# q and 24 gate units among K/V/U steps 33 to 46, entry states on GpSimd, x taken by k tile

## The chip, the cores and the metric

One Trainium2 chip, the same program on its 8 cores; no data passes between them. Each core computes 64 tokens of the prompt (and, for its keys, values and states, all prompt tokens ahead of them, in a window of 512) and one of the eight decoding sequences (4 new tokens). The metric is device time in microseconds of the slowest core. Smaller is better.

## The reference, cut to what matters

One layer of a decoder in float32, run for a prompt of 512 tokens and for 8 sequences of 4 new tokens with 2048 cached ones:

```python
z = rms_norm(x, norm_g) @ w_in                       # 2048 -> u, q, k, v (1024 each), f_logit, two gates (2048 each)
q, k = rms_norm(q per head), rms_norm(k per head); logf = log_sigmoid(f_logit + b_f)
h_t = abar * h_(t-1) + bbar u_t                      # complex, 64 groups x 64 states: an associative scan
y_ssm = gelu(Re(c h) + d u); y_ssm *= sigmoid(y_ssm @ w_glu + b_glu)
y_att = softmax(q k / sqrt(128) + c_q - c_k, causal) @ v     # c = cumulated logf; the sample also over 16 cache pages
merged = sigmoid(gate_ssm) * (y_ssm @ w_br_ssm) + sigmoid(gate_att) * (y_att @ w_br_att)
x = x + merged @ w_out
x = x + (silu(xn @ w_gate) * (xn @ w_up)) @ w_down           # xn = rms_norm(x), width 5632
```

The outputs are y, and for both inputs the new keys, values, logf and last states.

## The kernel before, in words

**Units.** Weights are streamed from HBM in units of 128 x 1024 float32 (512 KB). ScalarE rounds each to fp32r (`hi_to`, L395, the "high part"); VectorE subtracts that from the raw one, in place (`lo_to`, L403, the "low part" or split). TensorE then multiplies high by high, high by low and low by high. A *window* unit (`window_product`, L421) gives K, V or U for all 516 tokens: 48 matmuls, 16 of them (line 427 too) with the low part. A *small* unit (`product`, L406) serves only the core's own 68 tokens: six matmuls of 512 columns (L413, L414, L417). There are 48 window units (24 tiles of 128 channels, two steps each; tiles 0 to 7 are U, 8 to 15 K, 16 to 23 V), 16 q, 64 gate, 8 GLU, 32 branch, 32 output, 176 up and 88 down units: 464 high and low parts.

**Order and slots.** One unit order is shared by all engines. SP issues the loads in that order, each when its raw slot is free (`slot_free` waits until the unit that had the slot is used). ScalarE and VectorE run ahead of PE by the number of high slots. Raw slots: eight up to unit step 23, four up to the gates, then ten. High slots: four up to step 23, two up to the gates, then four. Two of the early four lie where `xo_hi` and `xo_lo` (the own columns of x) are later; four of the last ten raw slots lie in x's window area and open once all K/V/U steps are done. In the order, q stands four at a time behind steps 1 to 4, and all 64 gate units stand behind step 47, in a loop of their own (g = m // 8 is the column group, r = m % 8).

**The K/V/U stage** (steps m = 0 to 47) carries in program order on each engine: the sums of x's squares and `roots` for rstd (steps 0 and 1), the log-forget values, then powers of the state matrix (`build_powers`, alternately GpSimd and VectorE; `turn_powers`, `sum_blocks` on PE from step 6), B u (`bu`, `scale_bu`, steps 24 to 31), `local_states` on VectorE (seven rounds from step 32, two a step), the states that enter blocks of eight tokens (`h_in`, GpSimd, behind `s_loc`) and `add_blocks_of_states` on VectorE (L1715, eight rounds, two a step from step 42). K tiles also take a reciprocal root, V tiles turns and copies.

**The gate stage** does the gate units and beside them the prompt's attention for four pairs of heads (scores, maximum, exp, turn, values, one phase each at fixed r), then the sample's scores from 16 pages of cached keys, gathered by GpSimd (six page buffers, the first gather behind the last K/V/U step and behind `st_own`), and `sum_y`. **Behind it** come GLU with the cached values, both branches, the output projection and the FFN, all small units.

The lines that matter: PE waits and products L406 to L428, `gather` L771, entry states L1715 to L1729, local states L1693 to L1713.

Of the kernel before, what the change touches and what calls it, by code (L numbers as in the profile page):

```python
# [22 lines left out]
P = 128  # L23
# [7 lines left out]
HT = T // 2  # L31
# [22 lines left out]
Q_FROM, Q_EACH = 1, 4  # L54
Q_LAST = Q_FROM + 2 * UD // Q_EACH - 1


def u_win(m):

    return m + Q_EACH * min(max(m - Q_FROM, 0), Q_LAST - Q_FROM + 1)  # L60


def u_q(n):
    return u_win(Q_FROM + n // Q_EACH) + 1 + n % Q_EACH


U_GATE = 2 * UD + N_WIN * UW
U_GLU = U_GATE + N_GATES * UD
# [11 lines left out]
U_LATE = u_win(HS_STEP)  # L80
# [14 lines left out]
CQ_TILE = 20  # L95
XO_TILE = 20
Y_STEP = 54
# [10 lines left out]
def slots(phases):  # L108

    slot, before, last = [], [], {}  # L110
    for first, end, own in zip((0, U_LATE, U_GATE), (U_LATE, U_GATE, N_UNITS), phases):
        for n in range(first, end):
            s = own[(n - first) % len(own)]
            slot.append(s)
            before.append(last.get(s))
            last[s] = n
    return slot, before


def units_ahead(before):  # L120

    first = [U_GATE - 1 if b is None and n >= U_GATE else -1 if b is None else b for n, b in enumerate(before)]
# [21 lines left out]
def build(nc, a):  # L144
# [29 lines left out]
    ring_r, ring_h = len(RAW_SLOTS[1]), len(HI_SLOTS[1])  # L174
# [85 lines left out]
    q_nat = at("q_nat", [OWN, D_SSM], F32, o_a)  # L260
    q_sq = at("q_sq", [OWN, D_SSM], F32, o_a + 4 * D_SSM)
# [22 lines left out]
    h_mix = at("h_mix", [P, 2, 2, STILES, SCAN], F32, o_w)  # L284
# [6 lines left out]
    gates = in_x("gates", [OWN, 2 * D_MODEL])  # L291
# [37 lines left out]
    in_f = Area(o_x, o_ring_x)  # L329
# [3 lines left out]
    x2_g = in_f("x2_g", [P, KD, OWN])  # L333
# [11 lines left out]
    hi_at = [o_ring + (ring_r + i) * SLOT for i in range(ring_h)] + [o_xo, o_xo + SLOT, o_w, o_w + SLOT]  # L345
# [3 lines left out]
    in_window, over_mix = raw_at[10:], hi_at[4:]  # L349
    raw_slot, raw_before = slots(RAW_SLOTS)  # L350
    hi_slot, hi_before = slots(HI_SLOTS)
# [11 lines left out]
    def slot_free(eng, n, before, offset):  # L363
# [3 lines left out]
        elif n >= U_GATE:  # L367
            eng.wait_ge(s_bu, KH)
            if offset in over_mix:
                eng.wait_ge(s_scan, 1)  # L370
            if offset in in_window:
                eng.wait_ge(s_used, U_GATE - 1)
                eng.wait_ge(s_xo, 2)
# [47 lines left out]
    def window_product(pe, n, bank, s):  # L421
# [3 lines left out]
        def part(w, x, kt, first, last):  # L425
            for half in range(2):
                mm = pe.matmul(ps[:, bank + half, 0:HT], w[:, kt * P:(kt + 1) * P],  # L427
                               x[:, s * KW + kt, half * HT:(half + 1) * HT], start=first, stop=last)  # L428
# [3 lines left out]
        for kt in range(KW):  # L432
            part(whi, xn_hi, kt, s == 0 and kt == 0, False)
            part(whi, xn_lo, kt, False, False)
        pe.wait_ge(s_lo, n + 1)
# [63 lines left out]

    def up_bank(t):  # L500
# [9 lines left out]
    s_loc, s_hcar = sem("local_states_ready"), sem("states_in_blocks")  # L510
# [52 lines left out]
    with nc.Block() as block:  # L563

        @block.sync
        def _(sp):

            sp.dma_start(vecs[:, :], a["vecs"]).then_inc(s_in, 16)
            sp.dma_start(w_f[:, :, :], a["w_f"]).then_inc(s_in, 16)
            sp.dma_start(sel_f[:, :], a["sel_f"]).then_inc(s_in, 16)  # L570
            for c in range(4):
                sp.dma_start(x_raw[:, 4 * c:4 * c + 4, :], a["x_t"][:, 4 * c:4 * c + 4, :]).then_inc(s_x[c], 16)
                if c == 0:
                    sp.dma_start(disc[:, 0:3, :], a["ssm"]).then_inc(s_disc, 16)
                if c == 1:
                    load(sp, u_win(0), a["w_kvu"][0])
            load(sp, u_win(1), a["w_kvu"][1])
            for m in range(1, N_WIN * UW):
# [8 lines left out]
                if m > 1:  # L587
                    load(sp, u_win(m), a["w_kvu"][m])
# [4 lines left out]
                if Q_FROM <= m <= Q_LAST:  # L593
# [1548 lines left out]
```

## Time and profile before

| | us |
|---|---|
| median of 3 runs | 1141.35 (1141.12 to 1141.72) |
| the profiled execution, its own time | 1141.73 |
| its span, slowest core | 1139.9 (others from 1137.1) |
| PE, VectorE, ScalarE, GpSimd busy | 1036.6, 854.1, 603.8, 203.3 |
| read from HBM | 268.4 MB |
| last K/V/U product ends, first gate product starts | 426, 433.2 |

A timeline row has start, duration, engine, line, operation, output and inputs, and in brackets the idle time of the engine before it and what ended that. Consecutive like instructions are merged (x4). Matmuls overlap, so the time of a group on PE is read from one start to another start. The rows of a table by stretch give, in this order, the stretch, its length, the busy time (and instructions) of PE, PE's weight loads, VectorE, ScalarE and GpSimd, then the granted clock as a share of 2.4 GHz, the DMA share and GB/s.

### The profile page before, as it was taken

The numbers are of one execution on the slowest core, as the hardware profiler recorded it, in microseconds if no ns is written. First come the engines' busy times: TensorE is split into PE (matmuls) and PEld (weight loads), VectorE is DVE, ScalarE is ACT, GpSimd is POOL, SyncE is SP. The second block draws the span as 40 slices with busy tenths as digits, with TensorE's granted clock in tenths as the row PEclk, the third lists the DMA queues.
The fourth block names the chain that finished last, engine by engine and source line by source line (L and its number), as shares of the span: only waits on it lengthen the run. The fifth ranks groups of instructions, "written<-read, shape, count | busy, mean of one in ns | idle before, by whom it ended". The sixth has DMA issues, their size and how long they took to land.

```text
span 1139.9 us, 16016 instructions; the slowest of 8 cores (1137.1 to 1139.9 us)
## 1 busy us (share of the span) xinstructions
PE 1036.6 (91%) x6196; PEld 700.7 (61%) x6196; DVE 854.1 (75%) x1165; ACT 603.8 (53%) x722; POOL 203.3 (18%) x381
## 2 busy tenths in 40 slices
PE   4788999899996987899977899899999999999998
PEld 3577999899996984455444555454544444444444
DVE  5489677656799497777564698887878877777776
ACT  5354333331211214775484576876667766666665
POOL 1379444020082603003313000000000000000000
PEclk9889999999998998999999999999999999999999
DMA  9546213112221319989999999999999999999996
GB/s 275 156 125 189 71 42 112 56 66 75 75 75 50 96 60 304 328 264 317 324 320 333 292 336 324 329 329 328 333 325 327 328 331 328 328 329 331 327 322 238
DMA packets 75452, 270.64 MB, mean 237 GB/s; under 512 B 10140, under 2 KB 10308, under 8 KB 74540
## 3 DMA queue, kind: packets, MB, share of 16 engines
q1 hardware_dynamic: 68976, 251.12, 68.3%
q0 software_dynamic: 5248, 18.22, 5.1%
q8 instruction: 49, 0.80, 0.3%
q10 hardware_dynamic: 1152, 0.28, 0.1%
q14 instruction: 27, 0.22, 0.1%
HBM read 268.40 MB, written 1.18 MB: 236 GB/s over the span
## 4 chain that ended last, share of the span: by engine, by line
PE 40%; DMA 34%; DVE 18%; ACT 4%; issue 3%; POOL 0%; SPq 0%; DVEq 0%; ACTq 0%; POOLq 0%
PE ps L427 17%; DMA w_raw<-w_up 16%; DMA w_raw<-w_down 8%; DVE w_lo L403 7%; PE ps L417 7%; PE ps L413 5%; PE ps L414 5%; ACT w_hi L395 3%; DMA w_raw<-w_gate 3%; DMA page<-cache_v,idx 3%; DMA w_raw<-w_glu 2%; DVE h_mix L1704 1%; PE ps L1116 1%; DVE h_mix L1722 1%; DMA w_raw<-w_out 1%
## 5 line engine op out<-in xcount | busy, mean ns | idle before, releaser
L403 DVE TENSOR_TENSOR w_lo<-w_raw,w_hi 128x1024 fp32r<-128x1024 f32 x464 | 564.6, 1228 | 242.5 <-ACT w_hi L395 233.7
L395 ACT ACTIVATE w_hi<-w_raw 128x1024 fp32r<-128x1024 f32 x464 | 488.3, 1058 | 456.5 <-PE ps L427 193.0
L427 PE MATMUL ps<-xn_hi,w_hi 128*128 128x258 f32 x768 | 164.8, 297 | 6.6 <-ACT w_hi L395 6.6
L427 PE MATMUL ps<-xn_lo,w_hi 128*128 128x258 f32 x768 | 159.7, 290 | 0.0
L413 PE MATMUL ps<-w_hi,x_hi 128*68 128x512 f32 x352 | 140.5, 399 | 4.8 <-ACT w_hi L395 4.2
L414 PE MATMUL ps<-w_hi,x_lo 128*68 128x512 f32 x352 | 138.4, 393 | 0.0
L427 PEld LDWEIGHTS ps<-xn_hi,w_hi 128*128 128x128 f32 x768 | 125.5, 198 | 9.4 <-issue 8.3
L427 PEld LDWEIGHTS ps<-xn_lo,w_hi 128*128 128x128 f32 x768 | 124.0, 197 | 0.0
L417 PE MATMUL ps<-w_lo,x_hi 128*68 128x512 f32 x352 | 115.9, 410 | 6.2 <-DVE w_lo L403 1.1
L427 PE MATMUL ps<-xn_hi,w_lo 128*128 128x258 f32 x768 | 104.2, 290 | 12.6 <-DVE w_lo L403 12.6
L427 PEld LDWEIGHTS ps<-xn_hi,w_lo 128*128 128x128 f32 x768 | 99.4, 196 | 13.3 <-DVE w_lo L403 13.3
L417 PEld LDWEIGHTS ps<-w_lo,x_hi 128*68 128x68 f32 x352 | 39.5, 138 | 67.3 <-DVE w_lo L403 57.3
L413 PEld LDWEIGHTS ps<-w_hi,x_hi 128*68 128x68 f32 x352 | 48.5, 138 | 50.8 <-ACT w_hi L395 21.1
L413 PE MATMUL ps<-w_hi,h_hi 128*68 128x512 f32 x176 | 70.3, 399 | 1.1 <-ACT w_hi L395 0.7
L414 PE MATMUL ps<-w_hi,h_lo 128*68 128x512 f32 x176 | 69.3, 394 | 0.0
L414 PEld LDWEIGHTS ps<-w_hi,x_lo 128*68 128x68 f32 x352 | 48.6, 138 | 26.2
L413 PE MATMUL ps<-w_hi,xo_hi 128*68 128x512 f32 x128 | 53.5, 418 | 11.9 <-DVE stage L1683 7.0
L417 PE MATMUL ps<-w_lo,h_hi 128*68 128x512 f32 x176 | 57.8, 410 | 3.1
L414 PE MATMUL ps<-w_hi,xo_lo 128*68 128x512 f32 x128 | 51.5, 403 | 0.0
L417 PE MATMUL ps<-w_lo,xo_hi 128*68 128x512 f32 x128 | 41.2, 404 | 1.2 <-DVE w_lo L403 0.3
L417 PEld LDWEIGHTS ps<-w_lo,h_hi 128*68 128x68 f32 x176 | 19.6, 138 | 34.2 <-DVE w_lo L403 31.0
L413 PEld LDWEIGHTS ps<-w_hi,h_hi 128*68 128x68 f32 x176 | 24.2, 137 | 26.3 <-ACT w_hi L395 8.5
(400 smaller groups left out, 1236.8 us busy)
## 6 DMA issues: line engine op xcount, KB each, us to landing
w_raw<-w_up SPq DMA_DIRECT2D x176, 512.0 KB, 12.7
w_raw<-w_down SPq DMA_DIRECT2D x88, 512.0 KB, 12.9
w_raw<-w_gate SPq DMA_DIRECT2D x64, 512.0 KB, 12.4
w_raw<-w_kvu SPq DMA_DIRECT2D x48, 512.0 KB, 4.0
w_raw<-w_out SPq DMA_DIRECT2D x32, 512.0 KB, 8.5
w_raw<-w_q SPq DMA_DIRECT2D x16, 512.0 KB, 8.5
w_raw<-w_br_ssm SPq DMA_DIRECT2D x16, 512.0 KB, 15.9
w_raw<-w_br_att SPq DMA_DIRECT2D x16, 512.0 KB, 7.0
```

Source lines behind the costliest of these rows:

```text
L395: act.activation(w_hi[hi_slot[n]][:, :], w_raw[s][:, :], ACT.Copy).then_inc(s_hi, 1)
L403: eng.tensor_tensor(w_lo[s][:, :], w_raw[s][:, :], w_hi[hi_slot[n]][:, :].bitcast(F32), ALU.subtract)\
L413: pe.matmul(out, hi(KU * j + kt), whi[:, cols], start=j == 0 and kt == 0, stop=False)
L414: pe.matmul(out, lo(KU * j + kt), whi[:, cols], start=False, stop=False)
L417: mm = pe.matmul(out, hi(KU * j + kt), wlo[:, kt * NT:(kt + 1) * NT], start=False, stop=j == units - 1 and kt == KU - 1)
L427: mm = pe.matmul(ps[:, bank + half, 0:HT], w[:, kt * P:(kt + 1) * P], x[:, s * KW + kt, half * HT:(half + 1) * HT], start=first, stop=last)
L1116: mm = pe.matmul(ps[:, 5, m * 16 * BLOCKS:(m + 1) * 16 * BLOCKS], pw_nat[:, w % 2, s, g, :, :].rearrange("p c n -> p (c n)"), u_nat[:, w / ...
L1704: dve.also(eng.tensor_tensor(h_mix[:, f, c, :, :], at[0][:, c, :, :], a_bar[:, f, :].unsqueeze(2).broadcast_to([P, STILES, SCAN]), ALU.mult))
L1722: dve.also(eng.tensor_tensor(h_mix[:, f, c, :, :], h_in[:, c, :, :], a_j[f], ALU.mult))
```

## The change

The order of units becomes a list. Behind each of steps 33 to 36 stand three q units, behind step 37 the last four; behind each of steps 39 to 46 three gate units, 24 in all (column groups 0 to 2); 40 gate units remain behind step 47. The early ones take x's own columns from the window itself; their sums lie in banks 4 and 5. Four high slots last to step 46, where the xo copies now are; raw slots are eight to step 24, four to step 33, six to the remaining gates, then ten. The entry states leave VectorE; GpSimd does them in five operations a round behind the c_q product of step 40, and `st_own` and all gathers stay behind them. `local_states` does one round a step from step 33. Powers, B u and their loads move one or two steps. The remaining gates carry the attention in phases of four units instead of eight, the sample's scores one page a unit from the 20th, `sum_y` from the 30th. At the start, x's first quarter is the first load, ScalarE and VectorE alternate weights and x, PE waits for x tile by tile, and the square sums stand inside steps 1 and 2. The table of gates is split in two tensors, one over the powers' area.

```diff
-Q_FROM, Q_EACH = 1, 4
+Q_STEPS, G_STEPS = (33, 34, 35, 36, 37), tuple(range(39, 47))
+Q_LAST, SMALL = Q_STEPS[-1], 3
+G_EARLY = SMALL * len(G_STEPS)
-RAW_SLOTS = (0, 1, 2, 3, 4, 5, 6, 7), (0, 1, 2, 3), (8, 9, 0, 1, 2, 10, 11, 12, 13, 3)
+RAW_SLOTS = (0, 1, 2, 3, 4, 5, 6, 7), (0, 1, 2, 3), (1, 2, 3, 0, 8, 9), (2, 3, 0, 8, 9, 10, 11, 12, 13, 1)
 HI_SLOTS = (0, 1, 2, 3), (0, 1), (0, 1, 4, 5)
-HS_STEP = 23
+HS_STEP = 24
+XO_STEP = 46
+RAW_PHASES = u_win(HS_STEP), u_win(Q_STEPS[0]), U_REST
+HI_PHASES = u_win(XO_STEP) + 1, U_REST
-TURN_STEP = 6
-Q_TURN_STEP = 5
+TURN_STEP = 7
+Q_TURN_STEP = 38
-B_STEP, C_STEP = 20, 27
-BU_STEP = 24
-LOCAL_STEP = 32
+B_STEP, C_STEP = 22, 29
+BU_STEP = 25
+LOCAL_STEP = 33
-MIX_STEP = 42
-Y_STEP = 54
+CQ_STEP = 40
+Y_STEP = 30
+DEC_STEP = 20
...
@@ GpSimd, behind h_in, c_t and k_out
-            pool.sem_inc(s_hcar, 1)
+            pool.wait_ge(s_cq, 1)
+            own = blocks_of(slice(0, STILES))
+            for j in range(SCAN):
+                a_j = [a_low[:, c, :, SCAN - 1 - j].unsqueeze(1).unsqueeze(3).broadcast_to([P, 2, STILES, SCAN])
+                       for c in range(2)]
+                step(pool, pool.tensor_tensor(h_mix[:, :, :, :], h_in[:, :, :, :], a_j[0], ALU.mult))
+                step(pool, pool.tensor_tensor(own[:, :, :, :, j], own[:, :, :, :, j], h_mix[:, :, :, :], ALU.add))
+                step(pool, pool.tensor_tensor(h_mix[:, :, :, :], h_in[:, :, :, :], a_j[1], ALU.mult))
+                step.also(pool.tensor_tensor(own[:, 0, :, :, j], own[:, 0, :, :, j], h_mix[:, 1, :, :], ALU.subtract))
+                step(pool, pool.tensor_tensor(own[:, 1, :, :, j], own[:, 1, :, :, j], h_mix[:, 0, :, :], ALU.add))
+            pool.sem_inc(s_scan, 1)
-            pool.wait_ge(s_scan, 1)
-            pool.wait_ge(s_used, U_GATE)
+            pool.wait_ge(s_used, U_REST)
+            pool.wait_ge(s_xo, 2)
...
@@ ScalarE, the start
             window_hi(0)
+            hi_to(act, u_win(0))
             window_hi(1)
-            hi_to(act, u_win(0))
             squares(0)
             window_hi(2)
+            hi_to(act, u_win(1))
             window_hi(3)
-            hi_to(act, u_win(1))
             squares(1)
+            hi_to(act, u_win(2))
+            squares(2)
+            hi_to(act, first_ahead)
+            squares(3)
...
+            act.wait_ge(s_ang, 1)
+            act.activation(disc[:, 6, :], disc[:, 4, :], ACT.Sin).then_inc(s_trig, 1)
...
@@ ScalarE, in the steps
+                for kind, n, u in small_behind(m):
+                    hi_to(act, ahead[u])
+                    if kind == "gate" and n % UD == UD - 1:
+                        early_gate(n // UD, u)
...
+                if m == XO_STEP:
+                    act.wait_ge(s_used, HI_PHASES[0])
+                    act.activation(xo_hi[:, :, :], xn_hi[:, :, PAST:T].bitcast(F32), ACT.Copy).then_inc(s_xo, 1)
+                    act.activation(xo_lo[:, :, :], xn_lo[:, :, PAST:T].bitcast(F32), ACT.Copy).then_inc(s_xo, 1)
...
@@ PE, window_product with fresh x (steps 0 and 1)
+            if kt == KW // 2 and at_half:
+                at_half()
+            if fresh:
+                pe.wait_ge(s_xhi, s * KW + kt + 1)
...
@@ PE, in the steps
+                for kind, k, u in small_behind(m):
+                    t, j = divmod(k, UD)
+                    if k == 0:
+                        pe.wait_ge(*((s_hin, KH) if kind == "q" else (s_qt, 2)))
+                    elif kind == "gate" and j == 0:
+                        pe.wait_ge(*((s_cqc, 1) if t == 1 else (s_gate, t - 1)))
+                    product(pe, u, 4 + t % 2, own(xn_hi), own(xn_lo), j, UD)
...
@@ PE, the remaining gates
-                if r == 5 and 1 <= g <= 4:
-                    prompt_turn(g - 1)
+                pr = k // 4 - 1
+                if k % 4 == 2 and 0 <= pr < 4:
+                    prompt_turn(pr)
+                if k % 4 == 3 and pr + 1 < 4:
+                    prompt_scores(pr + 1)
+                if k % 4 == 3 and 0 <= pr < 4:
+                    prompt_values(pr)
+                if 0 <= k - DEC_STEP < N_PAGES:
+                    decode_scores(k - DEC_STEP)
...
@@ VectorE
-                if m == MIX_STEP:
-                    eng.wait_ge(s_hcar, 1)
-                for j in range(2 * (m - MIX_STEP), 2 * (m - MIX_STEP) + 2):
-                    if 0 <= j < SCAN:
-                        add_blocks_of_states(j)
+                if 0 <= m - LOCAL_STEP < SCAN - 1:
+                    local_states(m - LOCAL_STEP + 1)
...
+                    else:
+                        eng.wait_ge(s_const, 64)
+                        eng.wait_ge(s_scan, 1)
```

## Rows read from the trace of the kernel before

**Rows 1.** The page's second part: rate of all transfers in 40 slices
```profile
GB/s 275 156 125 189 71 42 112 56 66 75 75 75 50 96 60 304 328 264 317 324 320 333 292 336 324 329 329 328 333 325 327 328 331 328 328 329 331 327 322 238
```

**Rows 2.** Busy time by stretch: each engine, granted clock, DMA share, GB/s
```profile
126.60:433.20 306.60, 280.58 (x2226) 276.84 (x2225) 232.34 (x458) 78.81 (x152) 100.33 (x231) 0.97 0.24 75
433.20:552.00 118.80, 113.82 (x682) 64.46 (x683) 83.37 (x90) 75.34 (x78) 20.94 (x18) 0.97 0.97 309
552.00:1139.90 587.90, 547.28 (x2631) 281.46 (x2619) 452.42 (x429) 394.91 (x419) 20.54 (x16) 1.00 0.98 322
490.00:510.00 20.00, 20.00 (x107) 11.66 (x105) 13.74 (x16) 16.13 (x18) 0.94 (x1) 1.00 0.87 253
700.00:1120.00 420.00, 403.81 (x1623) 200.45 (x1622) 334.62 (x299) 290.46 (x296) 0.00 (x0) 1.00 1.00 329
```

**Rows 3.** PE's timeline with waits: three of six, a low part, q's turn
```profile
110.78 0.71 PE L1191 MATMUL ps<-ident,q_nat 68*128 68x68 f32 x8 [1.84 <-DVEq L1695]
...
218.30 1.10 PE L1245 MATMUL ps<-stage,ones 128*128 128x258 f32 x2 [3.64 <-DVE u_nat L1782]
...
347.68 3.81 PE L427 MATMUL ps<-xn_hi,w_lo 128*128 128x258 f32 x16 [7.86 <-DVE w_lo L403]
...
366.14 2.08 PE L427 MATMUL ps<-xn_hi,w_lo 128*128 128x258 f32 x16
...
433.24 0.69 PE L413 MATMUL ps<-w_hi,xo_hi 128*68 128x512 f32 x1 [7.04 <-DVE stage L1683]
```

**Rows 4.** PE's timeline from the first to behind the last of four q units
```profile
97.00 0.39 PE L413 MATMUL ps<-w_hi,xn_hi 128*68 128x512 f32 x1
...
102.55 0.60 PE L1210 MATMUL ps<-ident,stage 128*112 128x128 f32 x4
```

**Rows 5.** Timelines of ScalarE, VectorE and GpSimd in the start
```profile
16.36 1.04 ACT L395 ACTIVATE w_hi<-w_raw 128x1024 fp32r<-128x1024 f32 x1
...
44.80 0.18 DVE L1510 TENSOR_TENSOR disc<-disc 128x32 f32<-128x32 f32 x1
...
61.73 0.24 POOL L638 TENSOR_TENSOR a_bar<-disc 128x32 f32<-128x32 f32 x1 [16.39 <-ACT disc L875]
...
113.16 0.23 POOL L484 COPY a_low<-pw 128x64 f32<-128x64 f32 x1
126.02 0.10 POOL L468 MEMSET pw<- 128x4 f32 x1 [12.62 <-PE ps L1102]
...
140.87 0.24 POOL L484 COPY a_low<-pw 128x64 f32<-128x64 f32 x1
```

**Rows 6.** VectorE's timeline: k's root, local states, a split, entry states
```profile
342.32 3.38 DVE L1802 RECIPROCAL k_root<-k_root 128x516 f32<-128x516 f32 x1
...
352.28 2.33 DVE L1704 TENSOR_TENSOR h_mix<-hs,a_bar 128x256 f32<-128x256 f32 x4
...
357.03 1.23 DVE L403 TENSOR_TENSOR w_lo<-w_raw,w_hi 128x1024 fp32r<-128x1024 f32 x1
...
398.61 1.43 DVE L1722 TENSOR_TENSOR h_mix<-h_in,a_low 128x256 f32<-128x256 f32 x4
```

**Rows 7.** The page's sixth part: loads of window weights, us from issue to landing
```profile
w_raw<-w_kvu SPq DMA_DIRECT2D x48, 512.0 KB, 4.0
```

**Rows 8.** GpSimd's timeline: squares, two stretched operations, h_in, c_t, k_out
```profile
9.87 2.05 POOL L632 TENSOR_TENSOR sq_pool<-x_raw 128x516 f32<-128x516 f32 x2 [7.30 <-DMA x_raw<-x_t]
...
76.59 1.25 POOL L659 TENSOR_TENSOR disc<-a_pow 128x32 f32<-128x32 f32 x1
...
111.09 2.01 POOL L483 TENSOR_TENSOR pw<-pw_t 128x192 f32<-128x192 f32 x1
...
363.75 0.39 POOL L759 COPY h_in<-h_run 128x32 f32<-128x32 f32 x2 [22.39 <-DVEq L1771]
...
387.69 3.49 POOL L769 TENSOR_SCALAR c_t<-c_t 128x1024 f32<-128x1024 f32 x1 [0.20 <-POOL h_in L764]
391.13 0.93 POOL L780 DMA_DIRECT2D k_out<-k_t  x1
```

More of the change, by code:

```diff
@@ L53, with unit_order, small_behind @@
 N_WIN, N_GATES, N_GLU, N_BR, N_OUT, N_FFN, N_DOWN = 24, 8, 2, 4, 4, 11, 4
-Q_FROM, Q_EACH = 1, 4
-Q_LAST = Q_FROM + 2 * UD // Q_EACH - 1
-def u_win(m):
[L60 to L68, printed above, removed]
+Q_STEPS, G_STEPS = (33, 34, 35, 36, 37), tuple(range(39, 47))
+Q_LAST, SMALL = Q_STEPS[-1], 3
+G_EARLY = SMALL * len(G_STEPS)
+def unit_order():
+    order, q, g = [], 0, 0
+    for m in range(N_WIN * UW):
+        order.append(("win", m))
+        if m in Q_STEPS:
+            n = 2 * UD - q if m == Q_LAST else SMALL
+            order += [("q", q + k) for k in range(n)]
+            q += n
+        if m in G_STEPS:
+            order += [("gate", g + k) for k in range(SMALL)]
+            g += SMALL
+    return order
+ORDER = unit_order()
+PLACE = {unit: n for n, unit in enumerate(ORDER)}
+def u_win(m):
+    return PLACE["win", m]
+def small_behind(m):
+    end = u_win(m + 1) if m + 1 < N_WIN * UW else len(ORDER)
+    return [(*ORDER[u], u) for u in range(u_win(m) + 1, end)]
+U_REST = len(ORDER)
+U_GLU = U_REST + N_GATES * UD - G_EARLY
 U_BRS = U_GLU + N_GLU * UH
@@ L105, with slots @@
 ROWS = 32 * 4
-def slots(phases):
+def slots(phases, starts):
     slot, before, last = [], [], {}
-    for first, end, own in zip((0, U_LATE, U_GATE), (U_LATE, U_GATE, N_UNITS), phases):
+    for first, end, own in zip((0, *starts), (*starts, N_UNITS), phases):
         for n in range(first, end):
@@ L120, in units_ahead @@
 def units_ahead(before):
-    first = [U_GATE - 1 if b is None and n >= U_GATE else -1 if b is None else b for n, b in enumerate(before)]
+    first = [U_REST - 1 if b is None and n >= U_REST else -1 if b is None else b for n, b in enumerate(before)]
     ahead, k = [], -1
@@ L427, in part @@
                 mm = pe.matmul(ps[:, bank + half, 0:HT], w[:, kt * P:(kt + 1) * P],
-                               x[:, s * KW + kt, half * HT:(half + 1) * HT], start=first, stop=last)
+                               x[:, s * KW + kt, half * HT:(half + 1) * HT], start=first, stop=last,
+                               skip_group_check=fresh)
             return mm
@@ L1743, in _ @@
                     window_tile(i)
-                if Q_FROM <= m <= Q_LAST:
-                    for n in range(Q_EACH):
-                        lo_to(eng, ahead[u_win(m) + 1 + n])
+                for kind, n, u in small_behind(m):
+                    lo_to(eng, ahead[u])
                 if m == 2:
@@ L1858, in _ @@
+                gr, p = divmod(k - DEC_STEP + 2, 4)
+                if p == 0 and 0 <= gr < DEC_GROUPS:
                     if gr:
```

410 lines of the change are left out of this document (193 added, 217 removed).

## The prediction

> **What bounds the kernel now.** I read the page's 40 slices first. The first 15 slices move 42 to 189 GB/s apart from the very first (275), the later ones 264 to 333 [rows 1]. So there are two halves with different limits. The table by stretch [rows 2] gives their borders. From 433.2 us to the end the DMA share is 0.97 and 0.98, and from 700 to 1120 us it is 1.00 at 329 GB/s: this half ends when the last weight has landed, and TensorE, though 93 to 96% busy, follows the transfers. From 126.6 to 433.2 us the DMA share is 0.24 and PE is busy 280.6 of 306.6 us: here TensorE is the bound, and where it idles, the timeline names VectorE: six waits, 3.64, 2.74, 7.86, 2.88, 1.90 and 7.04 us, 26.1 in all, three of them shown [rows 3]. After such a gap the first matmuls run at half the clock: the low part of a window takes 3.81 us behind the gap of 7.86 us, and 2.08 us without one [rows 3], 1.7 more. For the gaps that end at 218, 258, 348 and 358 us that is about 7 us. The start, up to 126.6 us, is a chain of loads, splits, square sums and GpSimd's powers.
>
> The reader is to see one thing: transfers are the price of the second half, matmuls that of the middle, and the first half has bandwidth to spare. A gate unit is 512 KB, so it costs 0.524 MB / 329 GB/s = 1.59 us of the second half [rows 2]. On PE the four q units between 97.00 and 102.55 us take 5.55 us, 1.39 each [rows 4]. A small unit moved ahead of 433 us therefore changes 1.59 us of transfer for at most 1.39 us of PE time.
>
> **The change part by part.** Times are against the profiled execution: 1141.73 us, span 1139.9, the rest 1.8 us; the median of the runs is 1141.35, 0.4 below. By the same tables:
>
> *1. The tail loses 24 gate units.* 24 x 1.59 = 38.2 us of transfer, if the queue stays as full as now. The four window-area slots, the pages and x_own are as many as before, so the other transfers are the same.
>
> *2. Sixteen q units leave the start.* They take 16 x 1.39 = 22.2 us of PE there and come back at steps 33 to 37 for the same. What else stands on the start's path? Step 0 began at 17.55, released by the high part of its weights at 16.36, which stood behind eight conversions of x [rows 5]. Now x's first quarter is the first transfer, the conversion needs four tiles only and the table is loaded ahead: I put step 0 at 13. Steps 1 and 2 then wait for x's last quarter and for the square sums, for which GpSimd's squares take 2.05 us a pair [rows 8]: I estimate step 2 at 37, 3.4 us for the sums inserted in it, rstd and the first tile's copy finished at 56, and a wait of 3 us for that in front of step 4. Four steps of 5.8 us (a window has 48 matmuls, of which the 16 low ones take 2.08 [rows 3]) and the small turns end step 7 at about 83.
>
> Next is GpSimd's chain: it began at 61.73, released by ScalarE's sine, and its first powers were ready at 113.4 [rows 5], 51.7 us. Sine and magnitude come earlier now; the magnitude decides, behind x's last low parts (26), angles (29 instructions), a split (1.2) and itself (22 instructions), all at about 0.22 us from one to the next (0.18 us each [rows 5]): about 40. 40 + 51.7 = 92. But the next build of powers took 126.02 to 141.1 = 15.1 us [rows 5], and the one inside the 51.7 ran beside a row of q splits, its operations stretched up to 2.01 us [rows 8]; the q splits go. So the powers are ready between 83 and 92, and I take 88: PE waits some 5 us behind step 7, and step 8 starts at 89. It started at 126.6. Gain 37.6, of which 22.2 are q's: net 15.4. Both ends (step 8 at 84 and at 97) stay for the range. The sum_blocks and the DVE builds one step later keep their distance to this.
>
> *3. Steps 8 to 47.* Before: 306.6 us. Added: 40 small units x 1.39 = 55.6. Gone: 26.1 us of gaps and 7 us of slow matmuls behind them = 33.1, each with its reason. The gap at 218 went with a powers build just ahead of the u copy; builds move one step. That at 258 waited for the decay at the same step; bu moves one step. Those at 348 and 358 are two local_states a step; now it is one. Those of 423 and 433 are the entry states, about 4 us each (1.43 for the first four of their eight operations [rows 6]) and two a step; DVE loses these altogether.
>
> New gaps. VectorE in steps 33 to 39: one split of 1.23, three small ones 3.7, one local_states 4.75 (352.28 to 357.03 [rows 6]), and a share of k's root (3.38 [rows 6] and a product) or of the V copies: 10.3 to 15 us against PE's 5.8 + 4.2 + 0.4 = 10.4. DVE is thus level, with four high slots holding one window and three small units = 10 us of lead, so single steps over 10 us are covered. The exception is q's norm, which one window covers but for 1.84 us [rows 3]; with DVE fuller I put 3 us. The last three gate units and step 47 have two high slots; a split pair of 1.04 [rows 5] + 1.23 behind a unit of 1.39 costs about 1 us each, 3 us; the handover to the xo copies 1 us; for a slow clock behind these and an overrun of DVE 3 us. Together 10. Below, they could be 3; above, if DVE's overrun in steps 33 to 39 isn't covered (85 us of DVE against 70 of PE), 20.
> 306.6 + 55.6 - 33.1 + 10 = 339, so the first remaining gate unit starts at 89 + 339 = 428 against 433.2: 5.2 us earlier.
>
> The other engines: the splits on ScalarE are 4 x 1.04 = 4.2 us a step, covered by PE's 10.4. SP's queue gets 2 MB per step, 2.1/10.4 = 200 GB/s, under 329; a refill has six slots' lead with a window of 5.8 us in it against a landing of 4.0 [rows 7]. SP's loads of b_t and c_t keep their order. Cover lost there would show as splits waiting for w_q.
>
> *4. Entry states on GpSimd.* 24 operations of 512 elements and 16 of 256. The nearest row is its square of 516 elements, 1.02 us each (2.05 for two [rows 8]), nothing else being near. The other end: c_t's 1024 elements in 3.49 [rows 8] makes 1.75 for 512, and GpSimd is held up beside splits: an operation of 32 elements takes 0.24 us alone [rows 5] and 1.25 beside L403, and one of 192 took 2.01 [rows 8]. So 24 x 1.1 + 16 x 0.6 = 36 us at least, 24 x 2.2 + 16 x 1.6 = 78 at most; I take 60, as half of DVE's time is splits. The start: s_loc (about 80 us after step 33), h_in 23.7 us (363.75 to 387.5), c_t 3.5 and the issue of k_out 0.9 [rows 8]; so 108, and the end 144 to 186 after step 33, 168 likely, while the tail starts at 155. First to wait for it is decay_4 at the 18th remaining unit, 40 us into the tail, then page 0 at the 20th, since all gathers stand behind it on POOL's queue. 13 us late is hidden: until then the ring of ten slots takes the bandwidth. Cost 0; at 186 a few us.
>
> *5. Gate stage with the attention at four-unit steps.* Before, 64 units in 118.8 us, PE busy 113.8, DMA 0.97 [rows 2]. It is close to both bounds: at 490 to 510 us PE is 100% busy and the rate falls to 253 GB/s [rows 2], which loses 20 x (1 - 253/329) = 4.6 us. 64 x 1.39 = 89 of it are gates, about 25 the attention. Now 40 x 1.39 + 25 = 81 us of PE against (40 + 16 - 5 already there) x 1.59 = 81 of DMA: the same balance, a shorter cover. The exp waits for the max 5.5 us of PE work instead of 11. I add 3 us, with -2 and +10 as ends.
>
> **Sum.** 1141.7 - 38.2 (tail) - 5.2 (first half) + 3 (gate stage) = **1101.3 us**.
>
> **The rivals.** *A, GpSimd holds up VectorE.* In the rows GpSimd is the one that waits: splits stay at 1.22 to 1.23 while it stretches fivefold [rows 6, 8]. Were it the other way, each of four splits a step would wait up to one operation of 1.1 to 1.75 us: DVE 5.7 + 4 x 1.5 = 11.7 us a step against PE's 10.1, 1.6 x 7 steps = 11 us, and the same in the first 13 us of the tail: about 1114.
> The Trainium skill, "SBUF — State Buffer", section "Who interferes with whom", says that a VectorE instruction with two SBUF inputs and a GpSimd one that reads SBUF exclude each other, and whichever came first holds the ports to its end. By that rule, A; this trace shows only the one direction.
> *B, the gate stage becomes PE's.* For it: 100% at 490 to 510. Then its 24 units are worth 33.4 rather than 38.2, and the short chain stalls 1 us at each of four pairs and four groups: 5 + 8, less the 3 booked: about 1111.
> *C, the start gains more.* The powers free of splits at 83, few gaps in steps 33 to 47, no stage loss: -5, -7, -3: about 1087.
> *D, slower than before: the entry states end too late.* Place: decay_4, whose wait stands ahead of all splits on DVE. It is reached 40 us into the tail; every us that they end after that stops the splits, PE and, the ring being full, the transfers. 1101 + x > 1141 needs an end 80 us into the tail, that is 235 - 108 = 127 us for the 40 operations or 3.2 us each, where the longest row under 1024 elements is 2.01. From that point it decides: at 3.4 us each, 136 us, it is about 1150. Against it every row.
> *E, the change doesn't do what it says:* the second half still ends with the same transfers because the moved loads are issued no earlier. The first half's DMA share of 0.24 speaks against it. About 1140.
>
> **The numbers.** Forecast 0.60, A 0.13, B 0.12, C 0.10, D 0.03, E 0.02. The range goes from C to above A with start and gaps at their high ends: 1086 to 1121. A difference under 0.2% (2.3 us) can't be told from none; faster 0.95, within 0.02, slower 0.03.
>
> **What would show it.** The tail's start near 428 and 329 GB/s from there; step 8 near 89, released by GpSimd's powers; no PE gap above 3 us in steps 33 to 47 but q's turn; entry states ending 0 to 30 us into the tail, splits at 1.23 beside them. It is wrong if the tail starts after 440, if PE waits for splits in steps 33 to 46, or if the rate stays below 310 for most of the gate stage.

## The result: 8 us faster, not 40

The changed kernel takes 1133.49 us (median of 5 runs, 1132.05 to 1134.67) against 1141.35 us. The ratio is 0.9922, with a 95% interval of 0.9903 to 0.9941. On a second chip it was 0.9899 [0.9847, 0.9952]. The forecast was 1101.3 us with a range of 1086 to 1121, so both missed. Of 40 us forecast, 8 to 12 came. Here and below, times and ratios leave out the runs in which a die ran long at a lower granted clock, but on the first two chips of the experiments 11 of the 19 remaining runs of the kernel before still had a die near 0.95 and took about 1140 us instead of 1130, which can make the ratios there, the 0.9899 too, 0.004 to 0.006 too low.

The profiled run took 1134.67 us, its span 1132.3 (core 4, the slowest; the others from 1119.7). The page's rates of all transfers in 40 slices, to set against [rows 1]:

```profile
GB/s 271 142 78 57 57 124 27 85 57 73 189 200 140 188 209 236 181 281 241 329 315 331 273 337 322 331 324 332 326 321 334 327 324 333 324 332 324 332 331 224
```

Slices 11 to 16 (283 to 453 us) now move 140 to 236 GB/s, as meant: weights of the later half are fetched there. But slices 17 to 19 (453 to 538 us) have 181, 281 and 241, below the 329 of the tail. Before, slices 16 to 39 lay between 264 and 336. The table by stretch, with the columns of [rows 2]:

```profile
86.00:442.70 356.70, 339.54 (x2485) 311.27 (x2483) 264.56 (x452) 125.15 (x201) 139.54 (x251) 0.98 0.40 122
208.80:350.00 141.20, 127.03 (x877) 113.13 (x875) 107.75 (x142) 40.50 (x44) 33.16 (x63) 0.98 0.43 133
442.70:559.30 116.60, 95.60 (x747) 54.45 (x746) 79.75 (x89) 58.95 (x63) 59.82 (x46) 0.96 0.79 255
...
460.00:480.00 20.00, 11.68 (x50) 6.75 (x50) 13.33 (x14) 10.17 (x13) 17.96 (x16) 0.83 0.34 117
500.00:520.00 20.00, 16.63 (x114) 10.16 (x112) 9.11 (x10) 9.00 (x10) 2.45 (x2) 0.91 0.46 137
...
702.60:1120.00 417.40, 399.69 (x1607) 198.66 (x1605) 330.72 (x295) 288.29 (x292) 0.00 (x0) 1.00 1.00 328
```

442.7 is the first remaining gate product, 559.3 the last gate product (the GLU's first comes at 560.9), 702.6 the first of the FFN. The last row is as before (1.00, 329 GB/s): nothing was lost behind 702. The loss is in the rows above it. In the gate stage the DMA share is 0.79 where it was 0.97 [rows 2], and PE idles 21 of 116.6 us. The mean of the eight cores shows the same by stage (the forecast's 89 and 428 are of the slowest core, which stood 1.3 us behind the mean at the gate stage before):

| us, mean of 8 cores | before | forecast | after |
|---|---|---|---|
| step 8 starts (slowest core) | 126.6 | 89 | 86.0 |
| first remaining gate product | 431.9 | 428 | 440.3 |
| from the first remaining gate product to the FFN's first | 278.7 | 243.5 | 260.3 |
| from the FFN's first product to the end of the span | 428.3 | 428.3 | 425.7 |
| slowest core behind the mean | 1.0 | 1.0 | 6.0 |

The forecast of 243.5 is 278.7 - 38.2 + 3. The misses are 12.3, 16.8, -2.6 and 5.0 us: 31.5 together, and with the 1.3 of the slowest core 32.8, by which the span is longer than forecast. The timelines show what stands in them. ScalarE's timeline, high parts of window weights, made in steps 26 to 30:

```profile
225.82 1.06 ACT L419 ACTIVATE w_hi<-w_raw 128x1024 fp32r<-128x1024 f32 x1 [5.03 <-DMA w_raw<-w_kvu]
...
242.83 1.06 ACT L419 ACTIVATE w_hi<-w_raw 128x1024 fp32r<-128x1024 f32 x1 [9.94 <-DMA w_raw<-w_kvu]
...
258.62 1.06 ACT L419 ACTIVATE w_hi<-w_raw 128x1024 fp32r<-128x1024 f32 x1 [7.09 <-DMA w_raw<-w_kvu]
```

PE's timeline, the wait for GpSimd's powers ahead of step 8, one for VectorE's scaling of B u, and three in the gate stage:

```profile
84.93 1.10 PE L1163 MATMUL ps<-ident,pw 128*112 128x128 f32 x4 [4.40 <-POOLq L728]
...
231.07 2.18 PE L1191 MATMUL ps<-uz,b_t 128*128 128x272 f32 x4 [3.06 <-DVEq L1725]
...
466.54 1.11 PE L1337 MATMUL ps<-ident,prob 128*128 128x128 f32 x4 [8.27 <-DVE prob L1900]
...
481.59 0.66 PE L1337 MATMUL ps<-ident,prob 128*128 128x128 f32 x4 [3.37 <-DVE prob L1900]
...
493.74 0.66 PE L1337 MATMUL ps<-ident,prob 128*128 128x128 f32 x4 [1.95 <-DVE prob L1900]
```

PE waits 17.0 us in 4 for the normalised probabilities, where the forecast had 3 for the whole short chain. VectorE's timeline just ahead of the longest of these waits:

```profile
443.73 6.57 DVE L427 TENSOR_TENSOR w_lo<-w_raw,w_hi 128x1024 fp32r<-128x1024 f32 x3 [0.39 <-ACT w_hi L419]
450.22 0.68 DVE L1731 COPY v_nat<-ps 128x512 f32<-128x512 f32 x1
...
460.33 0.15 DVE L1915 TENSOR_SCALAR stat<-stat 128x1 f32<-128x1 f32 x1
460.63 4.57 DVE L427 TENSOR_TENSOR w_lo<-w_raw,w_hi 128x1024 fp32r<-128x1024 f32 x2
465.12 0.15 DVE L1899 RECIPROCAL stat<-stat 128x1 f32<-128x1 f32 x1
465.30 1.18 DVE L1900 TENSOR_SCALAR prob<-prob,stat 128x512 f32<-128x512 f32 x1
```

A split takes 2.2 us here instead of 1.23 [rows 6]. The max is ready at 460.5; two such splits stand between it and the product that PE waits for. GpSimd's timeline: the first two operations of eight rounds of additions, and the first page read behind the last of them.

```profile
407.42 1.22 POOL L815 TENSOR_TENSOR h_mix<-h_in,a_low 128x512 f32<-128x512 f32 x1
408.71 2.50 POOL L816 TENSOR_TENSOR hs<-hs,h_mix 128x512 f32<-128x512 f32 x1
...
478.04 1.05 POOL L826 DMA_INDIRECT page<-cache_k,idx  x1 [0.30 <-issue]
```

### The profile page after: what moved, and what is told of

It is laid out like the page before. It is cut to its first block, busy times and chain, and to the rows that moved or that the text cites. A ratio compares the mean times of both kernels' runs of the same rounds, so it can differ in the third digit from the quotient of the medians.

```text
span 1132.3 us, 15992 instructions; the slowest of 8 cores (1119.7 to 1132.3 us)
## 1 busy us (share of the span) xinstructions
PE 1032.1 (91%) x6196; PEld 699.4 (62%) x6196; DVE 845.8 (75%) x1101; ACT 601.0 (53%) x720; POOL 260.9 (23%) x421
## 4 chain that ended last, share of the span: by engine, by line
PE 37%; DMA 35%; DVE 16%; ACT 4%; POOL 3%; issue 3%; SPq 1%; DVEq 0%; POOLq 0%; ACTq 0%
PE ps L451 15%; DMA w_raw<-w_up 15%; DMA w_raw<-w_down 9%; DVE w_lo L427 9%; PE ps L441 6%; PE ps L437 5%; PE ps L438 5%; ACT w_hi L419 4%; DMA page<-cache_v,idx 3%; DMA w_raw<-w_glu 2%; DMA page<-cache_k,idx 2%; DMA x_raw<-x_t 2%; PE ps L1177 1%; DMA w_raw<-w_out 1%; DVE h_loc L1775 1%
## 5 line engine op out<-in xcount | busy, mean ns | idle before, releaser
L427 DVE TENSOR_TENSOR w_lo<-w_raw,w_hi 128x1024 fp32r<-128x1024 f32 x464 | 583.2, 1267 | 243.8 <-ACT w_hi L419 232.1
L451 PE MATMUL ps<-xn_hi,w_lo 128*128 128x258 f32 x768 | 101.4, 285 | 1.4 <-DVE w_lo L427 1.4
L451 PEld LDWEIGHTS ps<-xn_hi,w_lo 128*128 128x128 f32 x768 | 96.8, 191 | 2.1 <-DVE w_lo L427 1.6
L437 PE MATMUL ps<-w_hi,xn_hi 128*68 128x512 f32 x80 | 32.2, 402 | 2.3 <-DVEq L1725 2.3
L437 PE MATMUL ps<-w_hi,xo_hi 128*68 128x512 f32 x80 | 34.1, 427 | 0.0
L438 PEld LDWEIGHTS ps<-w_hi,h_lo 128*68 128x68 f32 x176 | 24.3, 138 | 13.2
```

The lines of the kernel that those rows point to most:

```text
L427: eng.tensor_tensor(w_lo[s][:, :], w_raw[s][:, :], w_hi[hi_slot[n]][:, :].bitcast(F32), ALU.subtract)\
L437: pe.matmul(out, hi(KU * j + kt), whi[:, cols], start=j == 0 and kt == 0, stop=False)
L438: pe.matmul(out, lo(KU * j + kt), whi[:, cols], start=False, stop=False)
```

## The experiments

From these rows came a theory of three causes. **Slots:** with four high slots in steps 24 to 32, where there are also only four raw ones, a load is issued when its unit is four ahead, lands late, and VectorE's scaling of B u stands behind its split. **Additions:** GpSimd's entry states stretch VectorE's splits, and the page reads stand behind them. **Cadence:** in phases of four units prompt attention is too short a chain for VectorE's queue. The rival was that the tail had no room anyway, so that anything recovered is given back in it.

Twelve kernels ran, four at a time on one chip each with the kernel before beside them (medians 1137.9, 1136.3 and 1143.8 us), so that across chips their ratios to it are what is compared. The changed kernel itself ran again on the second chip alone; what a single edit gains on the first or third is therefore read from ratios and stage starts of different chips. Kernels of one chip are best compared by their medians. The time and the ratio are given for each; "gate" is the mean start of the first remaining gate product, "to FFN" the mean time from there to the FFN's first product.

### First chip: the three causes one by one, and together

*Two high slots in steps 24 to 32.*

```diff
-HI_SLOTS = (0, 1, 2, 3), (0, 1), (0, 1, 4, 5)
+HI_SLOTS = (0, 1, 2, 3), (0, 1), (0, 1, 2, 3), (0, 1), (0, 1, 4, 5)
...
-HI_PHASES = u_win(XO_STEP) + 1, U_REST
+HI_PHASES = u_win(HS_STEP), u_win(Q_STEPS[0]), u_win(XO_STEP) + 1, U_REST
...
```

> Changed kernel, but with two high slots instead of four for steps 24 to 32 (four again from step 33). Theory L (loads): with four raw and four high slots the split of unit m+4 waits for a load that is issued only when unit m is used; VectorE's own work of step m (scale_bu) stands behind it and PE's next bu waits 5.8 us in five places, plus the slow clock behind them. With two high slots those waits go: about 8 us less, 1125.5. Rival: the waits of bu come from VectorE's own load there (k's root 3.4 us a tile), and fewer high slots only lose lead: 1133 to 1138.

Measured: 1115.61 us, 0.9809 [0.9751, 0.9867]; gate 430.4, to FFN 256.6. The high parts made from 208 to 350 us, this kernel:

```profile
L419 ACT ACTIVATE w_hi<-w_raw 128x1024 fp32r<-128x1024 f32 x37 | 39.0, 1060 | 78.6 <-PE ps L451 59.6 <-DMA w_raw<-w_q 9.6 <-DMA w_raw<-w_gate 5.4
```

Its row by stretch:

```profile
208.80:350.00 141.20, 135.44 (x956) 121.78 (x955) 120.57 (x163) 46.87 (x51) 31.36 (x62) 0.99 0.44 147
```

The same group in the changed kernel:

```profile
L419 ACT ACTIVATE w_hi<-w_raw 128x1024 fp32r<-128x1024 f32 x31 | 32.9, 1062 | 88.2 <-DMA w_raw<-w_kvu 40.6 <-DMA w_raw<-w_q 25.0 <-PE ps L451 14.7
```

ScalarE now waits for PE's products, which give slots free, and no longer for loads of w_kvu (40.6 us before); PE does 956 matmuls in the stretch where it did 877. The gate stage starts 10 us earlier (430.4 against 440.3, means of eight cores).

*The additions left out* (the five operations of the loop over `SCAN`; the states of own blocks then lack the entry states).

> Changed kernel with the entry states left out altogether (the states that the prompt's blocks start from are not added, so y of the prompt and its last states are not the reference's); GpSimd raises its signal at once and goes on to the gathers. Theory G (GpSimd's adds hold up splits and delay the cache pages): splits at the tail's start fall from 2.0 to 1.23 us, page gathers start with the tail, the stretch 460 to 480 us at 112 to 122 GB/s fills: about 12 us less, 1121. Rival C (the four-unit cadence of the attention is what stalls PE): 0 to 3 us less, 1131.

Measured: 1119.39 us, 0.9844 [0.9791, 0.9897]; gate 439.5, to FFN 250.3. VectorE's groups from 407 to 477 us, the changed kernel:

```profile
L427 DVE TENSOR_TENSOR w_lo<-w_raw,w_hi 128x1024 fp32r<-128x1024 f32 x24 | 46.5, 1965 | 15.0 <-ACT w_hi L419 14.6
L1731 DVE COPY v_nat<-ps 128x512 f32<-128x512 f32 x4 | 2.7, 678 | 0.0
...
L1914 DVE TENSOR_REDUCE stat<-prob 128x1 f32<-128x512 f32 x2 | 1.4, 686 | 0.1
...
L1900 DVE TENSOR_SCALAR prob<-prob,stat 128x512 f32<-128x512 f32 x1 | 1.2, 1183 | 0.0
```

The same without the additions:

```profile
L427 DVE TENSOR_TENSOR w_lo<-w_raw,w_hi 128x1024 fp32r<-128x1024 f32 x25 | 30.1, 1221 | 27.7 <-ACT w_hi L419 27.5
L1723 DVE COPY v_nat<-ps 128x512 f32<-128x512 f32 x4 | 2.7, 682 | 0.0
...
L1906 DVE TENSOR_REDUCE stat<-prob 128x1 f32<-128x512 f32 x2 | 1.4, 686 | 0.1
...
L1892 DVE TENSOR_SCALAR prob<-prob,stat 128x512 f32<-128x512 f32 x2 | 1.0, 486 | 0.1
```

Beside GpSimd's additions a split takes 1965 instead of 1221 ns and the scaling of the probabilities 1183 instead of 486, while a copy out of PSUM (678 and 682) and a reduction (686 and 686) stay as they are. The Trainium skill, "SBUF — State Buffer", section "Who interferes with whom", says which these are: a VectorE instruction with two inputs in SBUF, or one such as tensor_scalar in a mode that takes both ports, excludes a GpSimd one that reads SBUF, and whichever was first holds the shared pair to its end; a reduction, or one with at most one SBUF input outside those modes, does not. By that rule, the trace agrees in all four rows. Yet the longest wait in the gate stage only fell from 8.3 to 4.3 us, and PE still waited 12.9 us in 4 for the probabilities: the larger part of it isn't the additions'. The edit takes away two things at once, the stretched splits and the late page reads, and its gain is that of both.

*Two phases of lag in prompt attention:* turn and values of a pair come two units later, so that they fall into the second phase of four units behind the scores, no longer the first.

```diff
-                pr = k // 4 - 1
-                if k % 4 == 2 and 0 <= pr < 4:
+                pr = k // 4 - 2
+                if k % 4 == 0 and 0 <= pr < 4:
                     prompt_turn(pr)
...
-                if k % 4 == 3 and 0 <= pr < 4:
+                if k % 4 == 1 and 0 <= pr < 4:
                     prompt_values(pr)
...
```

> Changed kernel with the turn of the probabilities and the values two units later in each group of four (turn at the 8th instead of the 6th unit, values at the 9th instead of the 7th); scores, exp and everything else as they were. Theory C (cadence): PE's four waits for the probabilities, 17 us, fall under 4: 8 to 13 us less, 1122 to 1125. Theory G (the adds): only the three later waits of 8.7 us in all go, the first is made by the stretched splits: about 5 us less, 1128. If transfers set the stage anyway: 1133.

Measured: 1115.12 us, 0.9813 [0.9763, 0.9864]; gate 437.5, to FFN 249.0. PE's waits from 430 to 560 us in this kernel, in total, times, longest, and below it the first in the changed one:

```profile
PE ps L1346 <- DVE prob_t L1905: 6.9, 3, 4.4
PE ps L1337 <- DVE prob L1900: 3.1, 1, 3.1
```

```profile
PE ps L1337 <- DVE prob L1900: 17.0, 4, 8.3
```

17.0 us became 3.1, and 6.9 new ones stand at the values, which wait for VectorE's copy. From the first remaining gate product to the FFN it is 249.0 us where the changed kernel had 260.3 and 258.0, and the kernel with the high slots alone, on this chip, 256.6.

*All three.*

> The three edits together (two high slots in steps 24 to 32, entry states left out, turn and values two units later). If L, G and C each own their part: the sum, about 1103, which is where the prediction was (1101). Rival: the gate stage is then bound by the six page buffers, which let transfers idle until the 20th unit: about 1112.

Measured: 1100.39 us, 0.9686 [0.9636, 0.9736]; gate 430.3, to FFN 243.8. The forecast's 1101.3 of 1141.35 is 0.965: 0.4% off by this ratio, and up to 1% off, since the ratios of this chip can be too low. The stretch to the FFN, 243.8, is its 243.5. Each single edit of this chip stays at 1115.1 us or more. So the tail had the room: the rival falls. But this kernel leaves the additions out, and is not the one that was forecast.

### Second chip: which of them pays in a whole kernel, and what the idea is worth

*The changed kernel again.*

> The changed kernel as it is, once more, on the chip of this batch, so that the others can be set against it as well as against the kernel before. All theories: ratio to before 0.990 to 0.994, as in its first measurement (0.9922); if it came out near 0.983 instead, the single edits tried earlier (0.981, 0.984, 0.981) would have brought next to nothing and the theory of three causes falls.

Measured: 1124.05 us, 0.9899 [0.9847, 0.9952]; gate 440.3, to FFN 258.0.

*Two high slots and the lag together, additions on GpSimd.*

> Two of the three edits together: two high slots again in steps 24 to 32 and from 33 on, and prompt attention with one phase of four units more lag. The entry states stay on GpSimd, the computation is whole. Theory of three separate causes (slots, GpSimd's additions, cadence): slots and cadence lie in different stages, so their gains add: 0.9922 minus 0.0113 minus 0.0109, about 0.970, 1107 us; the remaining gate stage still shows the stretched splits and the page reads standing behind the additions. Rival (the tail's transfers only wait elsewhere, an earlier start is given back in the gate stage): not below 0.978.

Measured: 1107.32 us, 0.9757 [0.9705, 0.9809], and 0.9773 [0.9752, 0.9794] on the third chip; gate 430.1 and 431.6, to FFN 248.4 and 252.6. This lies between the theory's 0.970 and the rival's 0.978. From 0.9899, the changed kernel on this chip, the two single gains of 0.011 counted from 0.9922 would be 0.009 each and give 0.972, inside the first interval, but below that of the third chip (0.9752 to 0.9794). On the second chip alone the two edits take 16.7 us off the changed kernel (1124.05 to 1107.32). That they add in full is not shown.

*And the additions on VectorE,* two rounds behind each of steps 43 to 46.

```diff
...
+                if m == MIX_STEP:
+                    eng.wait_ge(s_hcar, 1)
+                for j in range(2 * (m - MIX_STEP), 2 * (m - MIX_STEP) + 2):
+                    if 0 <= j < SCAN:
+                        add_blocks_of_states(j)
...
```

> As the one before, but the eight rounds of additions are done by VectorE, two at a time behind steps 43 to 46, in the same five operations; GpSimd only waits for them before it reads pages. The computation is whole. Theory that it is GpSimd running beside VectorE that stretches the splits and holds back the page reads: the first page is read when the remaining gate units begin, the splits stay near 1.23 us, gate stage 100 to 105 us, ratio 0.966 to 0.970. Rival (VectorE has no room behind steps 43 to 46, where three early gate units also want splits: 40 operations of about 0.6 us are 24 us in 37 us): steps 43 to 47 lengthen by 8 us or more and the ratio is 0.973 or above.

Measured: 1113.44 us, 0.9811 [0.9759, 0.9864]; gate 442.0, to FFN 244.3. The splits are back at 1221 ns and the gate stage is 4 us shorter, but steps 43 to 47 are 12 us longer. VectorE's groups from 407 to 477 us:

```profile
L428 DVE TENSOR_TENSOR w_lo<-w_raw,w_hi 128x1024 fp32r<-128x1024 f32 x23 | 27.2, 1221 | 5.5 <-ACT w_hi L420 5.3
L1786 DVE TENSOR_TENSOR hs<-hs,h_mix 128x512 f32<-128x512 f32 x6 | 7.1, 1176 | 0.2
```

VectorE's idle time ahead of its splits is 5.5 us where it was 14.7 without this edit, and PE waits once 6.3 us for a split: VectorE has no room there. The rival was right. By the medians of this chip, 1107.3 and 1113.4 us (1103.6 to 1109.4 and 1112.5 to 1116.2), GpSimd is the better place for them, for all that it slows VectorE.

*All three edits, but no gate unit ahead of step 47* (additions left out as in the third).

```diff
-Q_STEPS, G_STEPS = (33, 34, 35, 36, 37), tuple(range(39, 47))
+Q_STEPS, G_STEPS = (33, 34, 35, 36, 37), ()
...
```

Two waits that hung on the early units move with them.

> The kernel with all three edits, its additions left out, and all 64 gate units behind step 47 again, none behind steps 39 to 46. It prices the idea of the change by itself against 0.9686. By the prediction's terms: the first half loses 24 units of PE work (about 29 us), and the DMA-bound tail gains 24 units of 1.59 us (38 us), so 0.9686 plus 9/1138, about 0.977. Rival (the units behind steps 39 to 46 bring nothing, since the tail isn't bound by transfers where they leave it): 0.9686 or less. Rival (they bring all 38 us): 1.002.

Measured: 1110.49 us, 0.9779 [0.9728, 0.9831]; gate 405.2, to FFN 279.9. Against the kernel with all three edits the 24 early units cost 430.3 - 405.2 = 25.1 us of the first half, 1.05 each, and save 279.9 - 243.8 = 36.1 us of the second, 1.50 each (forecast: 1.39 and 1.59). Net 11.0 us by the traces, 10.6 by the ratios, on two chips. This is what the early gates by themselves are worth; the rest of the gain of that kernel comes from start and middle, and from the additions that it leaves out.

### Third chip: how the causes work

*High slots and lag again:* 

> Two high slots in steps 24 to 32 and from 33 on, and two phases of lag in prompt attention, once more and on the chip of this batch, as the one that the next two are set against. Expected 0.973 to 0.979 of the kernel before (0.9757 the first time).

Its numbers stand with its first run above.

*The changed kernel, with the scaling of B u ahead of the split in VectorE's queue.*

```diff
+                if 0 <= m - BU_STEP < KH:
+                    scale_bu(m - BU_STEP)
                 lo_to(eng, ahead[u_win(m)])
...
-                if 0 <= m - BU_STEP < KH:
-                    scale_bu(m - BU_STEP)
```

> The changed kernel with its four high slots, and one thing moved: in steps 25 to 32 VectorE scales the finished state inputs ahead of the low split of that step, not behind it. If the loss of steps 24 to 32 is only that this scaling stands in VectorE's queue behind a split that waits for a late load, the waits for it (17 us with two high slots undone nowhere) vanish as with two high slots: remaining gate units begin near 430, ratio 0.979 to 0.983. Rival, that the late splits themselves hold the products (four slots of each kind, so a load is issued when its unit is four ahead and a high copy that is made four ahead brings nothing): the waits move to the splits and the ratio stays at 0.989 to 0.993.

Measured: 1129.05 us, 0.9871 [0.9845, 0.9898]; gate 435.2, to FFN 262.5. It lies between the two expectations. The gate stage starts 5 us earlier than in the changed kernel on other chips (440.3) and 3.6 later than with two high slots on this one (431.6): half, or somewhat more, of the ten us that two high slots give. PE's waits for this scaling fell from 4.9 and 5.8 us (cores 0 and 4) to 1.5 and 1.2; with those at the q products, the mean of the eight cores is 6.8 us in the changed kernel, 2.2 here and 1.2 with two high slots. But ScalarE still waits for loads. The high parts from 208 to 350 us:

```profile
L419 ACT ACTIVATE w_hi<-w_raw 128x1024 fp32r<-128x1024 f32 x33 | 35.1, 1062 | 85.9 <-DMA w_raw<-w_kvu 37.7 <-DMA w_raw<-w_q 26.8 <-PE ps L451 15.7
```

So the queue order is about one half of that cause; how the late loads themselves cost the other 4 to 5 us was not shown.

*The first six page reads between rounds four and five of the additions* (slots and lag as above).

```diff
             for j in range(SCAN):
+                if j == 4:
+                    pool.wait_ge(s_used, U_REST)
+                    pool.wait_ge(s_xo, 2)
+                    for i in range(CACHE):
+                        gather(i)
...
```

> Two high slots and two phases of lag, and GpSimd issues the first six page reads between the fourth and the fifth round of its additions, as soon as the window's products are done, not behind the eighth. Theory that the transfers lose 15 to 20 us between 450 and 470 because the reads stand behind the additions: the DMA engines are busy there (0.15 before), and 6 pages of 1.59 us, up to 9 us, are saved: ratio 0.969 to 0.973. Rival, that the stage is set by TensorE's waits for prompt attention and by the stretched splits, and the page reads fit in later: no gain, or the additions end 6 to 10 us later and hold up what reads the states: 0.975 to 0.979.

Measured: 1114.61 us, 0.9748 [0.9726, 0.9769]; gate 430.8, to FFN 249.4. Two slices of 10 us by stretch, this kernel, and behind them the same of the one without the edit:

```profile
460.00:470.00 10.00, 8.73 (x30) 6.21 (x32) 5.08 (x6) 2.87 (x5) 9.61 (x7) 0.54 0.74 281
...
490.00:500.00 10.00, 10.00 (x57) 6.06 (x56) 5.69 (x8) 4.04 (x4) 1.10 (x1) 0.84 0.46 170
```

```profile
460.00:470.00 10.00, 4.80 (x19) 3.55 (x18) 9.37 (x10) 2.83 (x4) 9.69 (x6) 0.52 0.17 53
...
490.00:500.00 10.00, 8.78 (x50) 6.00 (x49) 6.32 (x10) 6.67 (x8) 0.00 (x0) 1.00 0.91 337
```

The page reads fill the gap at 460, and it opens again at 490. PE's longest wait, for the copied probabilities, is 8.2 us here and 5.2 in the trace without the edit. The gain is 2.9 us by the ratio and 2.3 by the medians (1113.5 to 1115.0 against 1116.7 to 1117.8 us): less than the theory's, and the rival holds for the most part. That it is PE's queue that paces the stage is what the next edit tests.

*As that one, and the values one unit later.*

```diff
-                if k % 4 == 1 and 0 <= pr < 4:
+                if k % 4 == 2 and 0 <= pr < 4:
                     prompt_values(pr)
```

> As the one before, and TensorE's product with the values comes one gate unit later, so that the copy of the turned probabilities has two units instead of one. The waits for that copy (5.7 us in 2) go: 2 to 5 us below the one before if the remaining gate stage is still set by TensorE's queue, nothing if it is set by transfers by then.

Measured: 1108.06 us, 0.9686 [0.9664, 0.9708]; gate 430.9, to FFN 242.8. 7 us less than without the last edit, where 2 to 5 were expected. The waits for the copy were to go; of 10.7 us in 3 one of 5.6 us is left. By stretch, 433 to 550 and 500 to 520 us:

```profile
433.00:550.00 117.00, 105.62 (x804) 60.37 (x802) 83.22 (x97) 69.29 (x75) 56.86 (x46) 0.96 0.93 294
...
500.00:520.00 20.00, 20.00 (x253) 11.20 (x246) 13.68 (x15) 11.18 (x12) 8.82 (x9) 1.00 1.01 315
```

From 500 to 520 us PE is full and so are the transfers, where the changed kernel had 16.63 us and 0.46; over the gate stage the DMA share is 0.93 where it had 0.79. This kernel leaves nothing out and is the best of the whole ones: 24 to 27 us below the changed one by the ratios, of other chips (0.9899 and 0.9922 to 0.9686), with the additions on GpSimd. Splits beside them are still stretched (mean 1.63 us from 407 to 477). Its 242.8 is no more than the 243.8 of the kernel without additions, but that one has neither the early page reads nor the later values; what the additions cost in this kernel was not tried.

## Why the prediction was wrong, step by step

*What bounds the kernel: right.* Transfers behind 433 us, matmuls ahead of it. The last 430 us ran as before, at 328 GB/s.

*1, the tail loses 24 units: right.* 36.1 us of the 38.2, measured between two kernels without additions, once nothing else stands in the way.

*2, the start: right.* Step 8 at 86.0 against 89, powers at 84.93 against 88, PE's wait ahead of it 4.40 against 5.

*3, steps 8 to 47: failed, by 17.7 us on the slowest core* (356.7 against 339). PE idled 17.2 us of them where 10 were booked for gaps and slow clock together, and its busy time was longer too. The sentence that failed is the one on SP's queue, "a refill has six slots' lead". That holds from step 33. In steps 24 to 32 there are four raw slots, and with four high slots the split of unit m + 4 is asked for as soon as unit m is used, when its load has only been issued. Two high slots there give ten us back. The scaling of B u behind that split, which was not looked at, is about half of it. What VectorE does in steps 33 to 39, on which the working spent most of its care, made no such gap. With two high slots the gate stage starts at 430.4, mean of the cores, where 428 on the slowest is 426.7 in the mean; what these 3.7 us are stays open.

*4, entry states on GpSimd: price nearly right, "cost 0" wrong.* 60 us were taken; the eight rounds took 407.4 to 475.8, 68 us, and ended 33 us into the tail instead of 13, inside the margin of 40. No one waited for the states themselves. But "splits at 1.23 beside them" failed: 1.97. This is rival A, given 0.13 because in the rows of before only GpSimd's operations were stretched [rows 6, 8]. Those were operations of 32 and 192 elements beside splits of 1024. With 512 elements on GpSimd both directions show. A's price was 13 us; leaving out the additions, page reads behind them included, is worth 6 to 9 us by the ratios (0.9899 and 0.9922 to 0.9844, three chips). With the high slots and two phases of lag it is worth about as much: 0.9757 to 0.9686 on two chips, 248.4 to 243.8 us up to the FFN.

*5, the gate stage: failed, and this is a miss of 16.8 us.* Two terms. First, the stage was read up to 552 us, though in that kernel the last eight of the 64 gate units came behind that, the last product at 570.1. What PE was busy with up to 552 holds 56 units and not 64, and so about 36 us for the rest, not 25 (113.8 - 56 x 1.39): PE was said to need 81 us, and it was busy 95.6. The transfers, 0.79 of 116.6 us, are 92 us. "The same balance" was right, but it is a balance without slack, at 95 and not at 81. Second, 3 us were booked for the short chain. It took 17.0 us of waits for the probabilities, 2.5 for pages and 1.4 for splits, 20.9 in all, and with both sides level each us counts. Rival B had named this mechanism, "the short chain stalls 1 us at each of four pairs and four groups", at 8 us; the longest single stall was 8.27. The exp "waits for the max 5.5 us of PE work" looked at one link. The chain from scores to turn crosses ScalarE once and VectorE twice, each time behind the splits that VectorE's queue holds, and in four units of 1.39 us there isn't room for it. With two phases of lag and one unit more for the values, the waits for normalised and copied probabilities fall from 17.0 us in 4 to 6.5 in 2.

*The spread of the cores* was in no step: 5 us of the time are the slowest core's distance to the mean, which was 1.0 and is 6.0 us. No run shows why.

*The signs.* Of the three that would say it is wrong, two came plainly: the tail started after 440 (442.7), and the rate of the gate stage was 255 GB/s, below 310. The third came small: PE waited for splits in steps 33 to 46, but 2.1 and 1.4 us.

*The rivals and the range.* A and B both happened, A at two thirds of its price at most and B at about twice its 8 us, and the slots beside them. Each was priced against a forecast in which the other did not occur, and the range ended at 1121. Of C only the start came (step 8 three us early). D and E did not happen: the states were never late for their readers, and the moved loads were issued earlier.

## What to carry to other kernels

When a number of slots is raised, look for the smaller of the two rings that feed it: a copy made four units ahead needs loads that are more than four ahead, or whatever stands behind it in its engine's queue is late. When units are taken out of a stage, what was interleaved with them is compressed: count every crossing of engines in its chain against the units left, add lag before anything else, and read the stage up to its last product. Where two resources come out level, neither has slack to take up a stall, and several small rivals are one large one: price them together as well as one by one.

## What the runs showed that was not expected

An addition of 512 elements on GpSimd took 1.2 to 2.5 us, and beside them VectorE's scaling of 512 probabilities took 1183 ns instead of 486. In the kernel with high slots and lag PE waited 5.2 us for the copied probabilities, and from 460 to 470 us the granted clock was 0.52 (above), about 1.2 GHz. A stall thus cost more than its length, as at 231 us of the changed kernel, where four products took 2.18 us behind the wait of 3.06, and 1.08 at 239 us without one. And the eight cores, which ended within 2.8 us of one another before, ended 12.6 us apart after the change, with the same instructions on each; in the best kernel they still ended 13.0 us apart (1092.8 to 1105.8).
